# Hybrid decoder block on 8 cores: the last quarter of the scan's turning back computed in the scan's own place, and the first loads of x split by rows for both token halves

### What is the reference?

```python
x = layer_norm(ALPHA * x + 0.5 * swiglu(x, ffn1_w_in, ffn1_w_out))
x = layer_norm(ALPHA * x + token_mixer(x, ...))
x = layer_norm(ALPHA * x + 0.5 * swiglu(x, ffn2_w_in, ffn2_w_out))
e = (p @ ple_w_in) * sigmoid(x @ ple_w_gate)
x = layer_norm(ALPHA * x + e)
...
def token_mixer(h, ...):
    cb, cc, ch, su, g_conv, g_ssm = split(h @ w_in)
    y_conv = (cb * causal_depthwise_conv(cc * ch)) @ conv_w_out
    s = gelu(s5_scan(su, ...))          # diagonal complex state space scan
    ga, gb = split(s @ w_glu)
    merged = sigmoid(g_conv) * y_conv + sigmoid(g_ssm) * (ga * sigmoid(gb))
    return merged @ w_out
```

### Which lines change?

The program changes in four places, and PE, DVE and ACT keep the number of their instructions.

```diff
@@ SP, loads of x
                         if m == 1:
                             sp.wait_ge(s_out[s], 16)
+                        elif s == 1:
+                            full(sp, ("f", 0, 0, NF - 1, 1))
                         sp.dma_start(out=X[:, s, :], in_=x_v[m, :, s, :]).then_inc(s_x[s], 16)
@@ POOL, first loads
-        load_xt(0, 1)
+        for h, s_half in enumerate((s_xt[1], s_xt_k[1])):
+            pool.dma_start(out=XT[:, 4 * h:4 * h + 4, 512:1024],
+                           in_=xt_d[0, 1].rearrange("p (k c) -> p k c", k=8)[:, 4 * h:4 * h + 4, :]).then_inc(s_half, 16)
@@ PE, ffn_unit
-            for h in range(2):
-                for k in range(8):
-                    if (m, st, f, th, h, k) == (0, 0, 0, 0, 0, 4):
-                        pe.wait_ge(s_xt_k, 16)
-                    ins = pe.matmul(...)
+            hk = [(h, k) for h in range(2) for k in range(8)]
+            if (m, st, f) == (0, 0, 0):
+                hk.sort(key=lambda i: i[1] // 4)
+            for h, k in hk:
+                if (m, st, f, h, k) == (0, 0, 0, 0, 4):
+                    pe.wait_ge(s_xt_k[th], 16)
+                ins = pe.matmul(...)
@@ ACT, Gelu
                 if q == 0:
-                    act.wait_ge(s_sbf, 4 * m + 4)
+                    act.wait_ge(s_sbf, 4 * m + 3)
@@ DVE, rotate_out
-            t0, t1 = TR[0][:, :, :, 0:127], TR[1][:, :, :, 0:127]
+            t0, t1 = [t[:, :, :, 0:127] for t in (TR if q < 3 else (V[:, 0:4], V[:, 4:8]))]
```

More of the change, by code:

```diff
@@ L352, in build_program @@
     s_xt = [sem("xt_loaded%d" % i) for i in range(2)]
-    s_xt_k = sem("xt_second_half_loaded")
+    s_xt_k = [sem("xt_second_half_loaded%d" % i) for i in range(2)]
     s_last = sem("last_half_tile_done")
@@ L483, in pool_program @@
         load_f(0, 0, 0, (0,))
-        for h, s_half in enumerate((s_xt[0], s_xt_k)):
+        for h, s_half in enumerate((s_xt[0], s_xt_k[0])):
             pool.dma_start(out=XT[:, 4 * h:4 * h + 4, 0:512],
@@ L594, in ffn_unit @@
             take(key)
-            for h in range(2):
-                for k in range(8):
-                    if (m, st, f, th, h, k) == (0, 0, 0, 0, 0, 4):
-                        pe.wait_ge(s_xt_k, 16)
-                    ins = pe.matmul(bank(key, h), lhsT=w[:, k, 128 * h:128 * h + 128], rhs=XT[:, k, th * 512:(th + 1) * 512],
-                                    start=k == 0, stop=k == 7)
+            hk = [(h, k) for h in range(2) for k in range(8)]
[4 more added lines that the diff above has]
+                    pe.wait_ge(s_xt_k[th], 16)
+                ins = pe.matmul(bank(key, h), lhsT=w[:, k, 128 * h:128 * h + 128], rhs=XT[:, k, th * 512:(th + 1) * 512],
+                                start=k == 0, stop=k == 7)
             ins.then_inc(s_full, 1)
```

### Where does the old version spend its time?

The page is one execution under the profiler, slowest core; times in us unless marked ns, Lnnn a source line. Parts: engine busy times, 40 slices in busy tenths (PEclk is TensorE's granted clock), DMA queues, the critical chain, the costliest instruction groups (busy, mean ns, idle before and its releaser), DMA issues.

```text
span 1444.6 us, 20274 instructions; the slowest of 8 cores (1438.8 to 1444.6 us)
## 1 busy us (share of the span) xinstructions
PE 1403.3 (97%) x7152; PEld 655.7 (45%) x7152; DVE 709.4 (49%) x1162; ACT 419.5 (29%) x606; POOL 157.5 (11%) x230
## 2 busy tenths in 40 slices
PE   5999999999999999999999999999999999999995
PEld 2444444444444444444444444444444444444442
DVE  1688534389568221235752122435866752122577
ACT  2112323431325311124331111334232451111433
POOL 1110000000003011011320100000000221100022
PEclk9999999999999999999999999999999999999998
DMA  9985950324823598371497993012375319763211
GB/s 142 150 139 112 160 146 1 86 47 77 141 61 59 97 164 136 57 103 30 91 173 145 208 172 59 0 59 52 66 122 113 59 33 167 131 123 44 44 56 61
DMA packets 52576, 140.28 MB, mean 97 GB/s; under 512 B 20992, under 2 KB 29184, under 8 KB 47360
## 3 DMA queue, kind: packets, MB, share of 16 engines
q0 software_dynamic: 32768, 106.96, 45.4%
q1 hardware_dynamic: 19712, 32.03, 6.8%
HBM read 235.45 MB, written 10.49 MB: 170 GB/s over the span
## 4 chain that ended last, share of the span: by engine, by line
PE 87%; DVE 8%; DMA 2%; issue 2%; ACT 1%; POOL 0%; DVEq 0%; ACTq 0%; POOLq 0%
PE psall L599 40%; PE psall L612 21%; PE psall L662 4%; PE psall L748 4%; PE psall L784 4%; DVE arena L1023 3%; PE psall L773 2%; PE psall L753 2%; PE psall L761 2%; PE psall L650 2%; DMA arena<-x_t 2%; PE psall L580 1%; PE psall L669 1%; DVE arena L1286 1%; PE psall L796 1%
## 5 line engine op out<-in xcount | busy, mean ns | idle before, releaser
L599 PE MATMUL psall<-arena 128*128 128x512 bf16 x2816 | 614.7, 380 | 18.3 <-DMA arena<-x_t 15.4
L599 PEld LDWEIGHTS psall<-arena 128*128 128x128 bf16 x2816 | 275.0, 98 | 350.8 <-issue 24.8
L1263 DVE TENSOR_TENSOR arena<-arena,psall 128x512 bf16<-128x512 f32 x176 | 120.6, 687 | 384.1 <-ACT arena L886 370.0
L612 PE MATMUL psall<-arena 128*128 128x512 bf16 x1408 | 308.5, 379 | 0.0
L886 ACT ACTIVATE arena<-psall 128x512 f32<-128x512 f32 x176 | 105.2, 598 | 458.5 <-PE psall L599 416.2
L612 PEld LDWEIGHTS psall<-arena 128*128 128x128 bf16 x1408 | 137.1, 98 | 162.3
L840 ACT ACTIVATE arena<-arena 128x1024 bf16<-128x1024 f32 (+1 forms) x64 | 67.6, 1057 | 231.1 <-DVE arena L1047 231.1
L1047 DVE SCALAR_TENSOR_TENSOR arena<-arena,psall 128x1024 f32<-128x1024 f32 x48 | 58.6, 1221 | 135.5 <-PE psall L612 131.5
L1023 DVE TENSOR_TENSOR arena<-arena 128x16 f32<-128x16 f32 (+8 forms) x184 | 97.9, 532 | 20.1 <-ACT arena L881 2.8
L454 POOL DMA_DIRECT2D arena<-ffn_w_in x88 | 47.3, 546 | 465.1 <-PE psall L599 382.0
L1093 DVE SCALAR_TENSOR_TENSOR arena<-arena 128x1024 f32<-128x1024 f32 x64 | 81.7, 1276 | 29.6 <-POOL arena L481 25.9
(11 more groups left out here) (128 smaller groups left out, 969.1 us busy)
## 6 DMA issues: line engine op xcount, KB each, us to landing
arena<-ffn_w_in POOLq DMA_DIRECT2D x88, 512.0 KB, 11.2
arena<-ffn_w_out POOLq DMA_DIRECT2D x8, 1536.0 KB, 21.9
arena<-ffn_w_out POOLq DMA_DIRECT2D x8, 1280.0 KB, 19.4
arena<-x SPq DMA_DIRECT2D x16, 512.0 KB, 18.3
arena<-mix_w_g_ssm POOLq DMA_DIRECT2D x8, 1024.0 KB, 9.9
out<-arena SPq DMA_DIRECT2D x15, 512.0 KB, 2.7
arena<-mix_w_g_conv POOLq DMA_DIRECT2D x8, 768.0 KB, 7.3
arena<-ln_g SPq DMA_DIRECT2D x8, 512.0 KB, 5.5
```

The lines of the kernel that those rows point to most:

```text
L599: ins = pe.matmul(bank(key, h), lhsT=w[:, k, 128 * h:128 * h + 128], rhs=XT[:, k, th * 512:(th + 1) * 512], start=k == 0, stop=k == 7)
L612: ins = pe.matmul(bank(key, h), lhsT=H[:, k, s * 128:(s + 1) * 128], rhs=WOUT[:, k, h * 512:(h + 1) * 512], start=k == 0, stop=k == NF - 1)
L1263: free(dve.tensor_tensor(H[:, f, th * 512:(th + 1) * 512], TMPA[u % 2], bank(key, 1), ALU.mult), key)
```

### What were the times without the change?

| | us |
|---|---|
| median of 3 timed runs | 1447.52 (1446.82 to 1447.53) |
| the profiled execution | 1445.62 |
| its slowest core, first to last instruction | 1444.6 |
| its eight cores | 1438.8 to 1444.6 |
| PE busy on that core | 1403.3 (97%) |
| DVE, ACT, POOL busy | 709.4, 419.5, 157.5 |

### What did the forecast say?

PE bounds the kernel, busy 97% of 1444.6 us. Core 0's 1444.2 less 8.6 (stops, clock) and 1.7 (loads) gives 1433.9, 1434.9 with the execution's 1.0; with part of 1.9 carried over, 1436.0, range 1433.0 to 1440.5.

### What happened to the run time?

Change in run time: -0.79%.

| | before | after |
|---|---|---|
| median of the timed runs (five and six), us | 1447.52 | 1435.71 (1435.26 to 1436.93) |
| ratio after to before, 95% interval | | 0.9921 (0.9908 to 0.9935) |
| the profiled execution, us | 1445.62 | 1435.52 |
| its cores' spans, us | 1438.8 to 1444.6 | 1431.5 to 1434.5 |
| granted clock, mean of each core | 0.993 to 0.996 | 0.996 to 0.997 |

The change is faster by 0.8%, 11.8 us between the medians. The forecast was 1436.0 with a range of 1433.0 to 1440.5.

The account below looks back on a forecast made before the run.

Parts of the forecast that it names:

- The stop at y 3: PE's waits for ACT's Gelu before y 3, one per block, vanish: 6.3 us on core 6, 6.0 on core 0.
- The clock: PE's slower matmuls behind the y 3 stop return to full clock: 2.9 us on core 6, 2.6 on core 0.
- the sum: Both scan edits together, stops plus clock loss, save 9.2 us on core 6 and 8.6 on core 0.
- a part of it may be clock losses like those above: Of the 1.9 us between timed median and profiled execution, some is clock loss that goes away; 1436.0 taken, not 1436.8.
- The margin: At y 3's middle wait the fourth quarter is ready 0.4 us early, hiding products 10% (0.25 us) longer.
- The products in V: DVE's two fourth-quarter products take the same 2.53 us in V as before; no cost.
- SP's wait: SP's added wait before loading x is fulfilled 0.6 us before DVE frees the tables; costs nothing.
- The loads: At the start, splitting the second token half's x_t lets PE begin earlier: 1.7 us gained, 1.75 at most.
- the loads gain nothing: Rival: the split first loads gain nothing or lose a little, 1437.7 to 1438 us; chance 0.17.
- The split DMA: At the start, two 512 KB DMAs replace one of 1024 KB; most of the 2.0 us fixed cost is hidden.
- Which core decides: Core 0 was to have the slowest span after the scan edits, 1435.6 us against core 6's 1435.4.
- the second rival: PE's wait moves into y 3's middle, the clock may fall; 1.5 us delay costs 2 x 1.1; 1438 to 1441; chance 0.07.

Follow-up runs that it names:

- late_3: The changed kernel with three more copies of the second product in DVE's fourth quarter, which is ready 4.0 us later; 1447.9 us, ratio 1.0007.
- gelu_only: The changed kernel with only the earlier Gelu and the products in V, first loads and SP as before; 1436.1 us, ratio 0.9927.
- loads_only: The kernel before with only the split x_t loads and PE's new order in the first unit; 1445.2 us, ratio 0.9990.
- late_1: The changed kernel with one more copy of the second product in DVE's fourth quarter, about 1.3 us more DVE time; 1436.7 us, ratio 0.9929.
- late_2: The changed kernel with two more copies of the second product in DVE's fourth quarter, 2.66 us later; 1443.3 us, ratio 0.9972.
- v_only: The changed kernel with the Gelu waiting for all four quarters again, products still in V; 1444.6 us, ratio 0.9988.

### Why was the prediction right, and where it wasn't?

**The stop at y 3: held.** 6.0 us on core 0 went in full, in both blocks, and y 0 is what releases the Gelu now. The table of core 0 shows it: 5.7 us forecast and measured for block 0.

**The clock: the mechanism held, its size is the step that varies.** On core 0 the forecast 2.6 us is what block 0 gave. As one price for all stops it was too low: late_3's worst core lost 6.7 us beside its two stops, about 5 without the second fall, and the prediction's largest was 2.9. gelu_only's median fell by 10.5 us against 8.6 to 9.2 in the sum, while the mean of its spans fell by 8.9. The prediction met such a rest with "a part of it may be clock losses like those above", for the 1.9 us by which the median of before lay over its profiled execution. After's median is 0.2 us over its own, so nearly all of it went. The other timed runs say what it was. In 17 of the 18 of before beside gelu_only the slowest core had a granted clock of 0.993 or less; in all 18 together the cores at 0.996 took 1440.0 us as a mean and those at 0.992 took 1446.9. So the slowest core is one with a large clock loss, and that loss went with the stops.

**The margin: 0.4 forecast, 0.30 measured, 0.13 on the tightest cores of block 1.** No wait came there, so it cost nothing. But products longer by 10%, 0.25 us, would not have been hidden on those, as the prediction said they would.

**The products in V, SP's wait: held**, each by its own run.

**The loads: the step that failed.** The 1.7 us, with 1.75 as the most, had two errors that partly cancel: 1.35 us were there at SP's loads of x, and 1.1 to 1.3 in the mean spans of the timed runs. The gain at the start is 2.14 us as a mean, over the bound. The bound held fixed the landing of the last piece of `x_t` and, below it, the end of the fourth unit at 30.6. Neither stayed: on core 6 of after the fourth unit ended at about 29.0 (18.48 and 48 matmuls of 0.22). There, too, the last 8 matmuls could start at 31.06, where all 16 had started at 32.48: 1.42 us and the 1.75 for 8 matmuls make the 3.1 by which that core came earlier. By core the gain is 1.0 to 3.2 us, because the landings of one execution differ from those of another. Then the sum carried the gain to the end as if nothing lay between, and so left out the queue of table steps on DVE, which took back 0.8 us. The rival "the loads gain nothing" did not come about: loads_only has a ratio of 0.9990, but its interval reaches 1.0000, and only the traces and the mean spans tell its gain of about 1.1 us from nothing.

**The split DMA.** The DMA records of after, core 2, give the two halves of `x_t` (size, us from issue to landing) and POOL the time of issue. The first landing is of the first DMA, the second of the other.

```profile
5.36 1.57 POOL L492 DMA_DIRECT2D arena<-x_t  x2
```

```profile
arena<-x_t POOLq DMA_DIRECT2D x1, 512.0 KB, 23.1
```

```profile
arena<-x_t POOLq DMA_DIRECT2D x1, 512.0 KB, 25.7
```

They landed at 28.5 and, issued at about 6.1, at 31.8. The one DMA of 1024 KB landed at 32.25 on core 6 of before and at 31.9 on core 2. Over the eight cores the last landing is at 31.8 before and 31.4 after as a mean, and by core from 1.5 us earlier to 0.8 later. The Trainium skill (DMA: Bandwidth & Descriptors, Anatomy of one DMA) has about 2.0 us of fixed cost for each DMA. By that rule added in full the second half would have landed near 34, an estimate from its figure; the trace doesn't show such a cost in this busy queue.

**Which core decides: missed.** Core 0 was named, core 2 was it. With the stops gone the spans lie within 3.0 us, and what is left of the differences are late DMAs, which a profile of one execution can't foretell.

**The range** held the time near its forecast. That it was met within 0.3 us is luck in part: the slowest span was 1434.5 and not 1433.9, and the rest of the median over it was 1.2 us and not 2.1. Of the rivals none came about, though late_1 and late_3 build two of them: late_1, a delay of 1.3 us, cost 1.0 us in the median and 1.9 in the mean of the profiled spans, where the second rival had 2.2 for a delay of 1.5, and late_3 reached the old time at 4.0 us of excess.

### What carries over to other kernels?

A short stop of TensorE in a busy stretch costs more than itself from some length on: here nothing at 1.2 us, half as much again at 2.3, so a wait of 3 us is worth hunting even where it is 0.4% of the time. Its price differs by core and from one execution to the next, so look at all cores, and at the spans and clocks of several runs. When a buffer shared by two uses makes the wait, look for memory that is already dead at that point; here V's first rows were. And a gain at the start reaches the end only if every other engine that works at a fixed pace beside it has slack: look for the waits that grow in the traces of the changed kernel, not only for the ones that went.

### What did the runs show of the hardware that I hadn't expected?

- The clock fell after stops of 2.34 us on seven of eight cores in block 0 of late_2. After stops of 3.13 us in the same place of the program it fell on five cores in before, on seven in v_only and on all eight in loads_only.
- In late_3 the four cores of one die had a granted clock of 0.81 for some 4 us between 382 and 390 us, with the other four cores at 1.00; on core 5 PE had been busy without a gap for the 10 us ahead. So a low mean clock behind a stop need not be the stop's: 380 to 390 us of core 5 has 0.92, and none of it is the fall to 0.50.
- Products that are written into the tensor they read from (V, other rows) took as long as those written to another one: 2.53 us for both.
- One queued DMA of 1024 KB split into two of 512 KB landed its last byte 0.4 us earlier as a mean over the cores, within the scatter between executions.
